# Reordering the preparation of the next head pair in the RWKV loop of a two-block kernel

**Profiler page.** How to read it: one execution, slowest core, us unless ns; L and a number is a source line. 1 busy time by engine, 2 the same in 40 slices (tenths; PEclk the granted TensorE clock), 3 DMA queues, 4 the chain that set the end, 5 groups by cost and what they waited for, 6 DMA issues and landing times.

```text
span 2341.1 us, 39584 instructions
## 1 busy us (share of the span) xinstructions
PE 2149.9 (92%) x15562; PEld 1555.8 (66%) x15562; DVE 1351.4 (58%) x2348; ACT 789.8 (34%) x1433; POOL 623.5 (27%) x1126
## 2 busy tenths in 40 slices
PE   4998888599998999999989968999998999999996
PEld 4876677475554555555555536887786788888874
DVE  2166676357996444444459986888785333333344
ACT  1334543232102443434410036545453422223223
POOL 0453221140114888888601121111110000000001
PEclk9999999799999999999999978999999999999998
DMA  7322244222453111111135424887875223333320
GB/s 289 101 85 72 111 146 146 102 86 84 174 179 115 68 50 50 50 64 57 48 112 225 159 88 140 248 269 228 256 247 189 90 90 99 96 94 99 99 90 36
DMA packets 105000, 294.56 MB, mean 126 GB/s; under 512 B 12400, under 2 KB 49520, under 8 KB 96240
## 3 DMA queue, kind: packets, MB, share of 16 engines
q1 hardware_dynamic: 92464, 227.02, 30.1%
q0 software_dynamic: 12352, 65.02, 7.3%
HBM read 225.01 MB, written 66.98 MB: 125 GB/s over the span
## 4 chain that ended last, share of the span: by engine, by line
PE 82%; DVE 6%; DMA 5%; ACT 3%; issue 3%; SPq 1%; POOL 0%; ACTq 0%; DVEq 0%; POOLq 0%
PE psum L449 30%; PE psum L1704 8%; PE psum L2356 7%; PE psum L2138 4%; PE psum L2103 4%; PE psum L2520 4%; PE psum L2114 2%; PE psum L1004 2%; DMA lags<-const 2%; PE psum L2714 2%; PE psum L2181 2%; PE psum L2174 2%; PE psum L283 2%; PE psum L2127 2%; PE psum L2660 2%
## 5 line engine op out<-in xcount | busy, mean ns | idle before, releaser
L449 PE MATMUL psum<-split,w_split 128*128 128x512 f32 x1632 | 373.0, 390 | 3.7 <-DVE w_split L431 3.7
L449 PEld LDWEIGHTS psum<-split,w_split 128*128 128x128 f32 x1632 | 307.3, 188 | 68.1 <-DVE w_split L431 4.1
L431 DVE TENSOR_TENSOR w_split<-ring,w_split 128x512 fp32r<-128x512 f32 x188 | 133.2, 708 | 318.4 <-ACT w_split L426 318.2
L1923 POOL TENSOR_TENSOR early<-early 128x8 f32<-128x8 f32 (+6 forms) x672 | 277.6, 413 | 52.8
L426 ACT ACTIVATE w_split<-ring 128x512 fp32r<-128x512 f32 x188 | 118.8, 632 | 348.9 <-PE psum L449 345.6
L1704 PE MATMUL psum<-early,ring 128*128 128x512 f32 (+1 forms) x544 | 176.5, 486 | 0.0
L2356 PE MATMUL psum<-gate,ring 128*128 128x512 f32 (+1 forms) x512 | 165.4, 486 | 1.2 <-issue 1.2
L2520 PE MATMUL psum<-h,u_w 128*128 128x256 f32 (+1 forms) x768 | 150.2, 350 | 14.2 <-ACT u_t L2442 13.7
L449 PE MATMUL psum<-h,w_split 128*128 128x512 f32 x624 | 147.8, 397 | 8.5 <-DVE w_split L431 8.5
L1704 PEld LDWEIGHTS psum<-early,ring 128*128 128x128 f32 x544 | 103.6, 191 | 71.8 <-issue 64.7
L2356 PEld LDWEIGHTS psum<-gate,ring 128*128 128x128 f32 x512 | 97.2, 190 | 69.3 <-issue 62.7
(11 more groups left out here) (413 smaller groups left out, 3706.0 us busy)
## 6 DMA issues: line engine op xcount, KB each, us to landing
ring<-in_s_glu SPq DMA_DIRECT2D x64, 512.0 KB, 3.5
ring<-in_w_mod SPq DMA_DIRECT2D x48, 512.0 KB, 5.4
made_c_pow<-area POOLq DMA_DIRECT2D x16, 1152.0 KB, 5.0
c_pow<-made_c_pow SPq DMA_DIRECT2D x16, 1152.0 KB, 7.1
made_b_pow<-area POOLq DMA_DIRECT2D x16, 1024.0 KB, 4.7
b_pow<-made_b_pow SPq DMA_DIRECT2D x16, 1024.0 KB, 9.9
ring<-in_s_in SPq DMA_DIRECT2D x32, 512.0 KB, 6.7
ring<-in_w_in SPq DMA_DIRECT2D x29, 512.0 KB, 3.5
```

The costliest lines, as they stand in the source:

```text
L431: nc.vector.tensor_tensor(rounded(buffer(u, 1)), source(u), buffer(u, 0), ALU.subtract).then_inc(dve_done, 1)
L449: ins = nc.tensor.matmul(out, rounded(buffer(u, w)[:, ks]), values(x, k), start=(first and k == 0 and n == 0), stop=(last and k == UNIT_K ...
L1923: nc.gpsimd.tensor_tensor(o, a, b, op).then_inc(pool_done, 1)
```

**Timings so far.**

- time, median of 3: 2342.81 us (2338.57 to 2348.22)
- profiled execution: its own time: 2342.81 us
- profiled execution: span: 2341.1 us
- TensorE busy (PE): 2149.9 us, 92%
- VectorE busy (DVE): 1351.4 us, 58%
- ScalarE busy (ACT): 789.8 us, 34%
- GpSimd busy (POOL): 623.5 us, 27%
- loop of the four pairs: about 237 to 427 us of the span

**Computes.**

```python
def _rwkv7_branch(p_b, mu_b, w0, w_up, a0, a_up, k_k, k_a, r_k, gn_g, gn_b):
    p_b = _token_shift(p_b, mu_b)
    ...                                  # r, k, v, gate, wd, ad are slices of p_b
    w_raw = -jax.nn.softplus(-(w0 + jnp.tanh(wd) @ w_up)) - 0.5
    a = jax.nn.sigmoid(a0 + ad @ a_up)
    kk = heads(k * k_k)
    kk = kk * lax.rsqrt(jnp.sum(kk * kk, axis=-1, keepdims=True) + 1e-12)
    k = k * (1 + (a - 1) * k_a)
    rh, kh, vh, ah = heads(r), heads(k), heads(v), heads(a)
    decay = jnp.exp(-jnp.exp(heads(w_raw)))
    y = _rwkv7_scan(rh, decay, kh, vh, -kk, kk * ah)
    y = _layer_norm(y, gn_g, gn_b, GN_EPS)
    bonus = jnp.sum(rh * kh * r_k.astype(jnp.float32), axis=-1, keepdims=True) * vh
    y = (y + bonus).reshape(Bsz, T, D_B).astype(p_b.dtype)
    return y * jax.nn.silu(gate)
```

**Change tried.** In the loop and around it operations change places within the lists of the engines, and buffers change with them: the decay sigmoid writes `a_cm` and not `be_cm`, so that ScalarE now waits for the AKT product of the pair before (which reads `a_cm`) ahead of the next pair's square; the reciprocal writes `tmp` and not `kk` in place. The product with `r_k` (`prep_rk_dve`) moves behind the keys, the first reciprocal takes its place; `gn_out_dve` moves to the end of the step of its own group norm; the early vector rows move from before AKT to behind the first U; ScalarE's copy of the third vector batch moves behind the group-norm gain. No operation is added or dropped.

```diff
@@ -596,10 +596,10 @@
                     prep_scan_dve(dve, 0)
                     prep_decays_dve(dve, 0)
                 if FIRST_RAW + p == WD_JOB + 2:
-                    prep_rk_dve(dve, 0)
                     prep_recip_dve(dve, 0, 0)
                     prep_recip_dve(dve, 0, 1)
                     prep_keys_dve(dve, 0)
+                    prep_rk_dve(dve, 0)
                 if FIRST_RAW + p == WD_JOB + 3:
                     prep_operands_dve(dve, 0, 0)
                     prep_operands_dve(dve, 0, 1)
@@ -856,12 +856,14 @@
             pe_count.up("rw", q, "turned", tt)
 
         def prep_k_sq_act(act, q):
+            if q > 0:
+                act.wait_ge(*at("rw", q - 1, "AKT"))
             nc.scalar.activation(tmp[:, :], rkvg[:, 4 + q, :], ACT.Square, scale=col("k_k", q)).then_inc(act_done, 1)
             act_count.up("rw", q, "k_sq")
 
         def prep_sigmoid_act(act, q):
             act.wait_ge(*at("rw", q, "w_raw"))
-            nc.scalar.activation(be_cm[:, :], bank(6), ACT.Sigmoid, bias=col("w0", q)).then_inc(act_done, 1)
+            nc.scalar.activation(a_cm[:, :], bank(6), ACT.Sigmoid, bias=col("w0", q)).then_inc(act_done, 1)
             act_count.up("rw", q, "decay_sig")
             act.wait_ge(*at("rw", q, "a_raw"))
             nc.scalar.activation(b_rate[:, :], bank(7), ACT.Sigmoid, bias=col("a0", q)).then_inc(act_done, 1)
@@ -900,11 +902,11 @@
 
         def prep_scan_dve(dve, q):
             dve.wait_ge(*at("rw", q, "decay_sig"))
-            nc.vector.tensor_tensor_scan(g_cm[:, :], reset, be_cm[:, :], 0.0, ALU.mult, ALU.add).then_inc(dve_done, 1)
+            nc.vector.tensor_tensor_scan(g_cm[:, :], reset, a_cm[:, :], 0.0, ALU.mult, ALU.add).then_inc(dve_done, 1)
             dve.wait_ge(dve_done, dve_count.up("rw", q, "scanned"))
 
         def prep_decays_dve(dve, q):
-            nc.vector.tensor_tensor(a_cm[:, :], g_cm[:, :], be_cm[:, :], ALU.subtract).then_inc(dve_done, 1)
+            nc.vector.tensor_tensor(a_cm[:, :], g_cm[:, :], a_cm[:, :], ALU.subtract).then_inc(dve_done, 1)
             dve_count.up()
             g3 = g_cm[:, :].rearrange("p (c t) -> p c t", t=CHUNK)
             nc.vector.tensor_tensor(ke_cm[:, :].rearrange("p (c t) -> p c t", t=CHUNK),
@@ -915,24 +917,24 @@
         def prep_recip_dve(dve, q, part):
             hs = slice(part * CTX, (part + 1) * CTX)
             dve.wait_ge(*at("rw", q, "k_norm"))
-            nc.vector.reciprocal(kk[:, hs], kk[:, hs]).then_inc(dve_done, 1)
+            nc.vector.reciprocal(tmp[:, hs], kk[:, hs]).then_inc(dve_done, 1)
             dve.wait_ge(dve_done, dve_count.up())
 
         def prep_keys_dve(dve, q):
-            nc.vector.scalar_tensor_tensor(out=kk[:, :], in0=rkvg[:, 4 + q, :], scalar=col("k_k", q), in1=kk[:, :],
+            k_ = rkvg[:, 4 + q, :]
+            nc.vector.scalar_tensor_tensor(out=kk[:, :], in0=k_, scalar=col("k_k", q), in1=tmp[:, :],
                                            op0=ALU.mult, op1=ALU.mult).then_inc(dve_done, 1)
+            dve_count.up()
+            dve.wait_ge(*at("rw", q, "k_scale"))
+            nc.vector.tensor_tensor(k_new[:, :], k_new[:, :], k_, ALU.mult).then_inc(dve_done, 1)
             dve.wait_ge(dve_done, dve_count.up())
-            nc.vector.tensor_tensor(b_rate[:, :], kk[:, :], b_rate[:, :], ALU.mult).then_inc(dve_done, 1)
-            dve.wait_ge(dve_done, dve_count.up())
 
         def prep_rk_dve(dve, q):
-            dve.wait_ge(*at("rw", q, "k_scale"))
-            nc.vector.tensor_tensor(k_new[:, :], k_new[:, :], rkvg[:, 4 + q, :], ALU.mult).then_inc(dve_done, 1)
-            dve.wait_ge(dve_done, dve_count.up())
-            dve.wait_ge(*at("rw", q, "k_ss"))
             nc.vector.scalar_tensor_tensor(out=tmp[:, :], in0=rkvg[:, q, :], scalar=col("r_k", q), in1=k_new[:, :],
                                            op0=ALU.mult, op1=ALU.mult).then_inc(dve_done, 1)
             dve_count.up("rw", q, "rk")
+            nc.vector.tensor_tensor(b_rate[:, :], kk[:, :], b_rate[:, :], ALU.mult).then_inc(dve_done, 1)
+            dve.wait_ge(dve_done, dve_count.up())
 
         def prep_operands_dve(dve, q, part):
             v = nc.vector
@@ -1322,14 +1324,14 @@
                 state_pe(pe, i - 1, 1)
             if prep:
                 prep_raw_pe(pe, i + 1)
-            vec_rows_pe(pe, n0, EARLY, *([("vec", n0 - 1, "added")] if n0 > FIRST_GATE else []))
             akt_pe(pe, i)
             if scan:
                 state_pe(pe, i - 1, 2)
             u_pe(pe, i, 1)
+            vec_rows_pe(pe, n0, EARLY, *([("vec", n0 - 1, "added")] if n0 > FIRST_GATE else []))
+            dz_pe(pe, i, 1)
             if scan:
                 state_pe(pe, i - 1, 3)
-            dz_pe(pe, i, 1)
             vec_rows_pe(pe, n0, LATE)
             u_pe(pe, i, 2)
             if prep:
@@ -1396,20 +1398,21 @@
             if prep:
                 prep_tm_act(act, i + 1, 0)
             w_act_(act, i)
+            if prep:
+                prep_tm_act(act, i + 1, 1)
             if scan:
                 gn_sq_act(act, i - 1)
             if prep:
-                prep_tm_act(act, i + 1, 1)
                 prep_tm_act(act, i + 1, 2)
             if scan:
                 gn_std_act(act, i - 1)
             inject_act(act, i)
             if prep:
                 prep_tm_act(act, i + 1, 3)
+            if scan:
+                gn_gain_act(act, i - 1)
             if len(batches) == 3:
                 vec_copy_act(act, batches[2])
-            if scan:
-                gn_gain_act(act, i - 1)
             if i == 0:
                 gate_silu_act(act)
 
@@ -1428,28 +1431,27 @@
                 state_dve_(dve, i - 1, 3)
             if prep:
                 prep_decays_dve(dve, i + 1)
-            if i > 1:
-                gn_out_dve(dve, i - 2)
             dz_dve(dve, i, 2)
             if scan:
                 state_dve_(dve, i - 1, 4)
             if prep:
-                prep_rk_dve(dve, i + 1)
+                prep_recip_dve(dve, i + 1, 0)
             if scan:
                 state_dve_(dve, i - 1, 5)
+            dz_dve(dve, i, 3)
             vec_add_dve(dve, batches[0])
-            dz_dve(dve, i, 3)
             if prep:
-                prep_recip_dve(dve, i + 1, 0)
+                prep_recip_dve(dve, i + 1, 1)
             if scan:
                 state_dve_(dve, i - 1, 6)
             if prep:
-                prep_recip_dve(dve, i + 1, 1)
                 prep_keys_dve(dve, i + 1)
+                prep_rk_dve(dve, i + 1)
             dz_dve(dve, i, 4)
+            if prep:
+                prep_operands_dve(dve, i + 1, 0)
             vec_add_dve(dve, batches[1])
             if prep:
-                prep_operands_dve(dve, i + 1, 0)
                 prep_operands_dve(dve, i + 1, 1)
             dz_dve(dve, i, 5)
             if prep:
@@ -1461,6 +1463,7 @@
             chunk_maps_dve(dve, i)
             if scan:
                 gn_scale_dve(dve, i - 1)
+                gn_out_dve(dve, i - 1)
             if len(batches) == 3:
                 vec_add_dve(dve, batches[2])
 
@@ -1527,7 +1530,6 @@
             state_dve_(dve, q, 2)
             for k in range(4):
                 split_dve(dve, "mix_split", mix_split, mixT, k)
-            gn_out_dve(dve, q - 1)
             for c in range(3, NCHUNK - 1):
                 state_dve_(dve, q, c)
             vec_add_dve(dve, TAIL_BATCH)
```

**Effect.** New time over old: 1.0093, so slower.

| | before | with the change |
|---|---|---|
| time, median of 4 | 2344.98 us (2338.57 to 2348.22) | 2365.38 us (2361.62 to 2368.75) |
| ratio to before, 95% interval | | 1.0093 (1.0067 to 1.0118) |
| profiled execution: span | 2341.1 us | 2362.5 us |
| busy PE / DVE / ACT / POOL | 2149.9 / 1351.4 / 789.8 / 623.5 us | 2154.4 / 1347.4 / 789.4 / 620.1 us |

What follows compares the result with a forecast made beforehand. No engine is full; a chain around TensorE, VectorE and ScalarE sets the pace. Terms 1.8 + 1.1 + 3.7 + 1.9 + 5.4 + 2.0 + 1.4 - 1.4, about +16 us, less some slack, gave 2357 us, between 2345 and 2367.

Steps and rivals of the forecast that it cites:

- gn_out: Group-norm output operations in the tail: claimed to leave the tail, giving back about 1.4 us for two operations of 0.70.
- ScalarE's preparation behind AKT: Pair loop: next pair's preparation waits for AKT, delaying the copy of U; +1.8, +1.1, and +3.7 us including the next term.
- The copy behind the gain: Third vector batch's copy behind the group-norm gain: turn and next pair's products wait, +2.6 us; last pair keeps +1.9.
- The r*k product behind the keys: Product written after reciprocals and keys: TensorE's sum gets its input later, delaying the next Z update; +1.8 us in three pairs.
- the second addition: Pair loop: y now waits for a later add of a vector batch, about +1 us in two pairs.
- The reordered square of the group norm: Pair loop on ScalarE: the reordered group-norm copy adds +0.7 us twice.
- Vector rows no longer ahead of AKT: TensorE's list in the pair loop: rows leaving the place before AKT give time back, already counted in the other terms.

**Why the prediction came out as it did.**

The prediction said 2357 us, between 2345 and 2367, slower with chance 0.58. Measured were 2365.38 us, 20.4 us slower than before: the direction was right and the time lies inside the range, near its end. The sum was too small: about 16 us forecast, 21.1 in the stretch of the loop. Two of the costs measured below were not in the sum at all, so that the time still fell inside the range is owed to the range's width.

A step is meant from one pair's first product on TensorE to the next pair's, the stretch (217.2 us before, 238.3 with the change) from pair 0's first product to the square root of pair 3's group norm. In a step AKT, a product that needs VectorE's masks, stands ahead of five levels of doubling, each a product U and an update dZ.

**The main cause** is that the change makes five moves in the lists of VectorE and ScalarE that put an operation, or a new wait, ahead of a link of the chain that runs around the three engines. With four of them put back (the decay sigmoid's buffer, the r*k product ahead of the reciprocals, the copy of the third vector batch ahead of the gain, the two batch additions) the stretch fell from 238.3 to 221.9 us; with gn_out, the two operations that finish a pair's group norm, put back too it fell to 217.7, where before it was 217.2, and the kernel took 2345.11 us with a ratio to before of 1.0011 (0.9998 to 1.0024). None of the four is the cause by itself: put back alone, each gave 2.5 to 3.9 us of the stretch. gn_out was put back only on top of the four.

**ScalarE's preparation behind AKT: right.** The run that prepares the next pair was to start when AKT is done and to push the copy of U, which the first dZ needs, behind itself, at +1.8 and +1.1 us in the first two steps. With the change it started in step 2 at 344.31 us, 0.07 us after AKT's last matmul, took 4.14 us, and the copy followed at once; TensorE waited 4.7 us for these copies over three steps. The first dZ started 1.9, 1.1 and 1.5 us later after the step's first product than before. Putting the sigmoid's buffer back took 4.4 us out of the first three steps. Of the 4.14 us, 1.28 is the load of the activation table. The Trainium skill, "ScalarE: Activation LUTs", section "What ACT_TABLE_LOAD costs", gives 1283 ns for the load, which this trace shows, and 1380 ns more for a drain; no such drain stands in this trace, where the load starts 0.02 us after the square before it and the sigmoid 0.01 us after the load, and the trace decides.

**The copy behind the gain: right in mechanism and size at its place.** The turn of the third vector batch and the next pair's products wait for ScalarE's copy of the batch, which the change puts behind the gain of the group norm. From the end of the batch's last rows to the next pair's first product it took 0.7 us before and 3.5 with the change (334.15 to 337.67), 2.8 more against 2.6 forecast. With the copy put ahead again step 1 lost 3.7 us, but the stretch only 2.9.

**The r*k product behind the keys: right in mechanism, the size partly luck.** The forecast gave this term 1.8 us in each of three steps, at the fourth dZ, which stands behind the r*k sum. From the third to the fourth dZ the steps grew by 1.4, 2.1 and 2.1 us, but TensorE waited for the product only 0.9 us three times, and with the r*k order put back alone only 0.9, 1.0 and 1.1 us of that growth went. The rest is of the size of another wait in the same place, 1.1 us for the first batch addition, which the forecast didn't have. The term of the sum is thus mis-sized, 1.8 for about 1, and the growth came near to it because a second cause stood beside the first.

**The first batch addition: left out of the sum.** Moved behind the third Z update, it holds the next batch's rows on TensorE, which stand ahead of the fourth U: 1.1 us in each of four steps, 4.4 in all (3.3 and 1.1 in the view of waits). The forecast named only the second addition, which holds y, at +1 in two steps; there TensorE waited 1.5 us twice. Both additions put back alone gave 1.9 us over the four steps, since the wait at the r*k sum grew from 2.7 to 5.5.

**gn_out: the step that failed.** The forecast had it only as a gift of 1.4 us in the tail, and gave its new place no price. The tail was 0.2 us longer. It was indeed gone from its old place there, but in its new one it stands ahead of the state update that the tail's vector rows follow on TensorE; these rows began 10.2 us after pair 2's square root (442.75 minus 432.53), 8.9 before (423.83 minus 414.90), and the load of the output weights, which stands behind the rows on the chain, came 1.5 us later after that square root. In the loop gn_out stands ahead of the next pair's masks, which AKT waits for: with the copy put ahead again that wait grew from 7.0 to 13.8 us, and with the other four moves put back it fell from 14.3 to 9.1 once gn_out was put back too. Before, ahead of the second Z update, it ran in time in which VectorE had to wait anyway; in step 2 VectorE still idled 0.59 us behind it (start, duration, line, what is written and read, and in brackets the idle time):

```profile
345.61 1.24 DVE L1266 TENSOR_TENSOR rkvg<-rkvg 128x512 f32<-128x512 f32 x1
...
346.88 1.10 DVE L1269 TENSOR_TENSOR hT<-rkvg 128x512 f32<-128x512 f32 x1
...
348.58 0.69 DVE L1152 TENSOR_TENSOR ZZ<-psum,ZZ 128x512 f32<-128x512 f32 x1 [0.59 <-PE psum L1004]
```

Its price, with the other four moves undone, was 4.2 us.

**The reordered square of the group norm: the wait came, the cost isn't shown.** Forecast were +0.7 us twice. TensorE waited 2.8 us for the square over three steps, 1.6 before; but with only this and TensorE's own moves left the wait was 2.7 and the stretch 217.7 against 217.2 us.

**Vector rows no longer ahead of AKT: no gain worth the name.** The DMA waits of 3.5 us on those rows went, and in their place TensorE waited for the masks. With nothing left of the change but this, the first dZ's place and the order of the square, the stretch was 217.7 against 217.2 us. In that run TensorE waited 9.1 us for the masks ahead of AKT, so VectorE's masks, not the rows, set AKT's time.

The pattern agrees with what the Trainium skill says in "Trainium Architecture — The Big Picture", section "Inside one NeuronCore": each engine has its own instruction stream, and the engines meet only through semaphores. Here the busy times of all four engines changed by under 5 us each, and the time by 20.

**What to carry to other kernels.**

In a loop where no engine is full, price a move by two questions: what does the operation now stand ahead of in its own engine's list, and what does its new wait hold up behind it. An operation that runs in time its engine would wait anyway (gn_out ahead of the second Z update) cost nothing that shows there and 4.2 us elsewhere, and removing it from one chain isn't a gift until its new place is priced too. When several moves delay the same chain, undoing one can show only part of its cost, since another late link takes over: undo them together, and read the stretch, as totals here scattered by more than a single move was worth. Where one trace stands against another, compare from link to link as well as from step to step, since the clock can fall in a place that the edit doesn't touch.

**What the runs showed of the hardware.**

TensorE's granted clock made step 2 dearer than its waits. With the change, while TensorE waited for the copy of U in step 2 it was busy 1.52 of 4 us, and then ran its first dZ at the lower of its two levels, 1.2 GHz (0.50 granted): 3.49 us for the 64 matmuls, 2.08 in steps 0 and 1. Two rows of the windows view of the changed kernel (window, length, busy us and instructions of PE, PEld, DVE, ACT, POOL, then the granted clock, DMA share and GB/s), and the matmuls themselves:

```profile
346.00:350.00 4.00, 1.52 (x41) 1.28 (x32) 3.16 (x6) 3.06 (x6) 0.70 (x1) 0.89 0.00 0
350.00:352.00 2.00, 2.00 (x44) 2.00 (x42) 0.69 (x1) 0.00 (x0) 0.00 (x0) 0.50 0.00 0
```

```profile
348.87 0.93 PE L1006 MATMUL psum<-UA,ZZ 64*64 64x64 f32 x16 [2.48 <-ACT UA L1096]
349.54 1.12 PE L1006 MATMUL psum<-ZZ,UA 64*64 64x64 f32 x16
350.39 1.12 PE L1006 MATMUL psum<-UA,ZZ 64*64 64x64 f32 x16
```

Sixteen such matmuls took 0.63 us at the full level. About 1.4 us of step 2's 9.4 is this (from the first to the second dZ it took 6.4 us before and 7.7 with the change), and no wait in the profile names it. It comes on top of another such stretch that both kernels had near the start of step 2: 0.50 granted from 338 to 341 us before, when the first U ran, and from 339 to 342 us with the change, when the products ran.

The clock didn't make the loss as a whole. Over the stretch of the loop its mean was 0.93 before and 0.89 with the change; with the r*k order alone put back it was 0.93 again, and the stretch was still 17 us longer than before. In that run the low level fell on the first dZ in steps 0 and 1, and took back about 1.5 us in each of what the edit gave.
